# Page attention with keys turned by VectorE in 32x32 blocks, queries spread over blocks, and a shifted plan for the gate products

## The chip, the cores and the metric

The program runs on one core of one Trainium2 chip. The metric is the device time of one launch in microseconds (us); lower is better. Engines are called PE (matrix engine, with its weight loads PEld), DVE (VectorE), ACT (ScalarE), POOL (GpSimd) and SP (SyncE, which here only issues DMAs). All data are f32. The line numbers in rows of before are those of the kernel before.

## What is computed

One inference step of a one-layer hybrid decoder, for a prompt of 1024 rows and for 8 samples of 8 new rows each. The change touches the forgetting attention of the samples over their paged cache, and the order in which the gate products of the prompt are mixed with it and with the dilated attention of the samples.

```python
def fox_sample(q, k_new, v_new, logf_new, kv_past, logf_past):
    P = kv_past.shape[1]              # 2048 keys = 16 pages of 128, by page_table
    k_all = concat([kv_past[:, :, 0], k_new], axis=1)      # 8 heads of 64
    v_all = concat([kv_past[:, :, 1], v_new], axis=1)
    c = jnp.cumsum(concat([logf_past, logf_new], axis=1), axis=1)
    c_q = c[:, P:]
    s = jnp.einsum('bqhd,bkhd->bhqk', q, k_all) * (dh ** -0.5)
    s = s + c_q.transpose(0, 2, 1)[..., None] - c.transpose(0, 2, 1)[:, :, None, :]
    s = jnp.where(mask[None, None], s, -jnp.inf)           # causal among the 8 new keys
    p = jax.nn.softmax(s, axis=-1)
    return jnp.einsum('bhqk,bkhd->bqhd', p, v_all)

def mixer_merge(o_fox, o_dil, gate_fox, gate_dil, w_br_fox, w_br_dil, w_mix_out):
    y_fox = o_fox.reshape(B, S, W_FOX) @ w_br_fox
    y_dil = o_dil.reshape(B, S, W_DIL_OUT) @ w_br_dil
    merged = sigmoid(gate_fox) * y_fox + sigmoid(gate_dil) * y_dil
    return merged @ w_mix_out
```

## The kernel before

Each engine's instruction stream is merged from generators by `weave`: each generator yields a due time in the units of `PLAN`, and the one that is due first emits its next piece. So two numbers of `PLAN` per part set how densely its instructions stand among the others. The order is fixed when the program is built; on the chip each engine runs its own stream in that order and waits on semaphores.

The page stage of the samples (`fox` in `PLAN`) runs beside the gate products of the prompt. `gates_pe` emits, for 48 units, 8 matmuls at L2246 (w_in gate columns) and 4 or 2 at L2254 (the branch output), each with 352, 368 or 304 columns; ACT takes the tanh (L2284) and DVE multiplies and adds (L2299, L2302, L2305). One matmul of the code shows as two MATMUL instructions in the trace, except a transpose, which shows as one.

For each of 8 samples `paged` lists these events; `pages_pe`, `pages_act` and `pages_dve` emit each engine's share of them:

- **T**, 16 per sample: four PE transposes of 128x128 (L1599) of a page of keys (128 keys x 512) into a psum bank; DVE (L1658, odd pages) or ACT (L1665, even pages) copies the bank into `kts`.
- **S**, after each fourth page: four matmuls, 16 query rows (two heads by eight rows) x 512 keys (L1615). **N** is the same for the 64 new keys. **D**: DVE adds the bias and takes the maximum (L1702), after each S. **M**: DVE reduces five maxima (L1707), then ACT takes the exponentials of all 2112 columns at once with their sum (L1670).
- **P**, 5 per sample: PE transposes of the weights (L1624, 17 in all), DVE copies (L1717). **V**, 4 per sample: 16 matmuls (20 in the last) with 16 weight columns each (L1635). **O**: DVE scales (L1731), one PE transpose (L1642), DVE copies (L1735). P, V and O of a sample stand among the T and S of the next.

K pages are loaded by SP (`foxk_sp`, ring of 6), V pages by ACT's queue (`foxv_page_act`, ring of 8), 256 KB each into 128 partitions. Bias rows are spread by POOL's queue (`foxbias_pool`), four DMAs of 32 KB for each S. `foxprep` makes the bias rows ahead of the stage. The dilated attention of the samples (`dil`) follows, among the remaining gate products; it goes through the same `paged` functions. After it come the remaining gate units, the gates of the samples (`gs`) and the mix.

## Time and profile before

| what | value |
|---|---|
| time, three runs | 2615.91, 2620.23, 2621.1 us; median 2620.23 |
| profiled execution | 2616.37 us, its span 2614.6 us |
| page stage | 787.2 to about 1099 us of the span (312 us) |
| dilated samples | about 1099 to 1216 us |
| PE busy over the span | 2576.3 us (99%) |
| DVE, ACT, POOL busy | 1240.2, 515.1, 178.6 us |

The span is the stretch of the execution that the trace covers. A page of the profile lists busy time by engine, the span in 40 slices, DMA queues, the chain of work that ended last and the costliest groups; the trace behind it answers for any stretch. "x8" in a row counts instructions; "[3.87 <-DVE L356]" is the time an engine sat idle ahead of it and what ended that.

### The profile page before, as it was taken

Reading aid. Unit: us, or ns where it says so; the run is one execution under the profiler, and the core shown is the slowest. Engines: PE = TensorE matmul, PEld = TensorE weight load, DVE = VectorE, ACT = ScalarE, POOL = GpSimd, SP = SyncE. Lnnn points to the kernel's source line nnn. Section 1 sums busy time; section 2 is a strip of 40 time slices with the busy share of each in tenths; the row PEclk is TensorE's granted clock in tenths of the full one; section 3 lists DMA queues with packets and bytes.
Section 4 is the critical chain, followed back from the end, with each engine's and each line's share of the span. In section 5 each row is a group of like instructions: output and inputs, shape, how many; then the busy total and the mean of one; then the engine's idle time right before and its main releaser. Section 6 shows DMA issues by size and latency. Waiting matters only on the chain.

```text
span 2614.6 us, 38053 instructions
## 1 busy us (share of the span) xinstructions
PE 2576.3 (99%) x14402; PEld 1833.6 (70%) x14402; DVE 1240.2 (47%) x2999; ACT 515.1 (20%) x1127; POOL 178.6 (7%) x284
## 2 busy tenths in 40 slices
PE   8999999999999999999999999999999999999999
PEld 7766566666656666676445885558888888888887
DVE  2577553333253333353553443356666666644432
ACT  2233223222202222121011112311121212110002
POOL 1000002132202222000000000000000000000000
PEclk9999999999999999999999999999999999999999
DMA  5000202201118888786215004434543542163201
GB/s 199 16 11 12 64 4 63 64 20 38 31 39 258 249 268 266 229 272 221 101 49 213 33 18 149 152 82 137 176 144 124 164 148 68 33 203 94 67 31 69
DMA packets 208476, 299.24 MB, mean 114 GB/s; under 512 B 20941, under 2 KB 145246, under 8 KB 207254
## 3 DMA queue, kind: packets, MB, share of 16 engines
q1 hardware_dynamic: 149462, 192.47, 22.8%
q10 hardware_dynamic: 42976, 89.26, 10.6%
q0 software_dynamic: 15856, 15.07, 2.3%
q8 instruction: 116, 1.90, 0.3%
q14 instruction: 66, 0.54, 0.1%
HBM read 270.43 MB, written 65.71 MB: 129 GB/s over the span
## 4 chain that ended last, share of the span: by engine, by line
PE 95%; DMA 2%; DVE 1%; ACTq 1%; issue 1%; ACT 0%; SPq 0%; DVEq 0%
PE psum L3051 22%; PE psum L3433 11%; PE psum L1240 10%; PE psum L2246 8%; PE psum L2334 4%; PE psum L629 4%; PE psum L2733 4%; PE psum L1599 3%; PE psum L2435 3%; PE psum L2254 3%; PE psum L873 3%; PE psum L890 2%; PE psum L2711 2%; PE psum L1615 2%; PE psum L1635 2%; PE psum L901 1%
## 5 line engine op out<-in xcount | busy, mean ns | idle before, releaser
L3051 PE MATMUL psum<-arena 128*128 128x272 f32 x2464 | 568.0, 394 | 1.2 <-DVE arena L3125 1.2
L3051 PEld LDWEIGHTS psum<-arena 128*128 128x128 f32 x2464 | 470.0, 191 | 98.6 <-issue 1.3
L1240 PE MATMUL psum<-arena 128*128 128x512 f32 (+3 forms) x960 | 286.4, 460 | 3.4 <-DVE arena L738 3.4
L3433 PE MATMUL psum<-arena 128*128 128x256 f32 (+1 forms) x1584 | 288.1, 356 | 0.0
L2246 PE MATMUL psum<-arena 128*128 128x368 f32 (+1 forms) x768 | 279.1, 475 | 1.2 <-DVE arena L2182 0.6
L3433 PEld LDWEIGHTS psum<-arena 128*128 128x128 f32 (+1 forms) x1584 | 252.4, 178 | 34.7 <-issue 3.2
L1240 PEld LDWEIGHTS psum<-arena 128*128 128x128 f32 (+1 forms) x960 | 150.8, 180 | 93.6 <-issue 82.9
L3154 DVE TENSOR_TENSOR arena<-arena,psum 128x272 f32<-128x272 f32 (+2 forms) x330 | 111.6, 377 | 112.9 <-PE psum L3051 112.1
L2246 PEld LDWEIGHTS psum<-arena 128*128 128x128 f32 x768 | 127.8, 190 | 52.3 <-issue 14.8
L1599 PEld LDWEIGHTS psum<-arena 128*128 128x128 f32 x848 | 105.1, 141 | 69.2 <-issue 45.8
L3175 DVE SCALAR_TENSOR_TENSOR arena<-arena 128x1024 f32<-128x1024 f32 x88 | 113.1, 1285 | 52.6 <-ACT arena L3077 51.1
L1658 DVE COPY arena<-psum 128x512 f32<-128x512 f32 (+1 forms) x108 | 73.6, 681 | 128.1 <-PE psum L1599 127.9
L3075 ACT ACTIVATE arena<-arena 128x1024 f32<-128x1024 f32 x44 | 54.3, 1233 | 401.3 <-DVE arena L3154 401.3
L3545 DVE TENSOR_TENSOR arena<-arena,psum 128x256 f32<-128x256 f32 (+1 forms) x128 | 46.6, 401 | 178.9 <-PE psum L3433 178.8
L1599 PE MATMUL psum<-arena 128*128 128x128 f32 x848 | 127.4, 273 | 3.3 <-DMA arena<-in_cache_fox_kv 1.7
L2334 PE MATMUL psum<-arena 128*128 128x512 f32 x256 | 122.0, 596 | 0.0
L1665 ACT ACTIVATE arena<-psum 128x512 f32<-128x512 f32 (+1 forms) x108 | 63.6, 589 | 294.1 <-PE psum L1599 287.0
L629 PE MATMUL psum<-arena 128*128 128x272 f32 x448 | 117.4, 400 | 0.0
L2733 PE MATMUL psum<-arena 128*128 128x272 f32 x448 | 108.2, 392 | 0.0
L2254 PE MATMUL psum<-arena 128*128 128x352 f32 (+2 forms) x288 | 100.8, 457 | 0.0
L2435 PE MATMUL psum<-arena 128*128 128x512 f32 x224 | 98.0, 593 | 0.8 <-issue 0.8
L629 PEld LDWEIGHTS psum<-arena 128*128 128x128 f32 x448 | 79.6, 190 | 24.7 <-issue 12.1
(285 smaller groups left out, 2988.0 us busy)
## 6 DMA issues: line engine op xcount, KB each, us to landing
arena<-in_cache_fox_kv ACTq DMA_DIRECT2D x128, 256.0 KB, 4.7
arena<-in_cache_fox_kv SPq DMA_DIRECT2D x128, 256.0 KB, 5.0
out_win_s<-in_cache_win_kv ACTq DMA_DIRECT2D x8, 4080.0 KB, 15.1
arena<-in_w_up SPq DMA_DIRECT2D x44, 512.0 KB, 6.4
arena<-in_w_down SPq DMA_DIRECT2D x14, 1408.0 KB, 6.5
arena<-in_cache_win_kv SPq DMA_DIRECT2D x16, 1024.0 KB, 8.1
arena<-in_cache_mem_kv SPq DMA_DIRECT2D x16, 1024.0 KB, 6.2
out_y_p<-arena SPq DMA_DIRECT2D x20, 512.0 KB, 2.7
```

The source lines that it names most:

```text
L629: last = pe.matmul(banks[q % 3][:, 0:QT4], w, r, start=(k == 0), stop=(k == 3))
L1240: last = pe.matmul(banks[c0 // 512][p0:p0 + r, 0:n], xn_tile(k, g, t), wD[g][:, k, w0:w0 + n], start=(k == 0), stop=(k == KD - 1))
L1599: last = pe.transpose(a["turn"][n % 2][:, x * P:(x + 1) * P], k, ident)
L2246: last = pe.matmul(banks[0][:, 0:cw], w[:, k, :], xnT[:, k, c0:c0 + cw], start=(k == 0), stop=(k == KD - 1))
L2254: last = pe.matmul(banks[1][:, 0:pw], w[:, 8 + k, :], oT[:, k, c0:c0 + pw], start=(k == 0), stop=(k == kn - 1))
L2334: last = pe.matmul(banks[h], lhs(k)[:, t * P:(t + 1) * P], w[h][:, k, :], start=(k == 0), stop=(k == KD - 1))
L2435: last = pe.matmul(mix_out(u), merged[:, ks, tok + t * P:tok + (t + 1) * P][:, k, :], wm[side][:, ws, :][:, k, :], start=(k == 0), stop=(k ...
L2733: last = pe.matmul(query_bank(n), w[:, k, :], r[:, k, XT4 * p:XT4 * p + XT4], start=(k == 0), stop=(k == 3))
L3051: last = pe.matmul(bank_of(j, x, p), w[:, k, :], r[:, k, Q4 * p:Q4 * p + Q4], start=(k == 0), stop=(k == 3))
L3154: last = dve.tensor_tensor(dst, dst if base is None else view(base), view(bank), ALU.add)
L3175: dve.scalar_tensor_tensor(out=tp, in0=up[:, tap:tap + S], scalar=w, in1=tp, op0=ALU.mult, op1=ALU.add).then_inc(done, 1)
L3433: last = pe.matmul(down_out(u)[p0:p0 + r, 0:n], hT(f)[:, tok + t * P:tok + t * P + r], slot[slots[c]][:, f - fa, c0:c0 + n], start=(f == f ...
```

## The change

**Keys.** A page is no longer transposed by PE. DVE turns it with one instruction (L2110 of the kernel after): 128x512 as 16 x 16 blocks of 32x32, each turned in its place, from the landed page straight into `kts`. A key's 64 values then lie in two blocks of 32, and each partition group of 32 holds its own quarter of the keys. The queries are laid out to match (`q_blocks`, made by 16 DVE copies of 32 partitions per sample, `fox_query_blocks`), so that S for four pages is 16 matmuls with 32 query columns x 128 keys (L2017) in place of 4 with 16 x 512. N is 8 matmuls of 8x8.

**Softmax.** The scores of a sample fill two whole psum banks. D comes once, at the sample's end, as two 128x512 instructions (L2126) (two of 128x8 for N stand earlier); M is five small dependent DVE instructions (L2130 to L2142), since the four partition groups hold parts of one row; ACT takes the exponentials in four instructions (L2078). The sums need one PE matmul (L2046) and three DVE instructions (L2156 to L2160). P takes 10 PE transposes in 3 pieces, and 5 DVE copies.

**Values.** Since keys lie in groups by partition, a V page is loaded into 32 partitions with four keys each (32x4x512, L1867), four pages filling a tile; the ring is 3 tiles and a last one. V itself is the same 16 or 20 matmuls (L2060). The K ring is 5. Bias rows come by 64 DMAs of 64 KB instead of 128 of 32 KB.

**Plan.** `fox` ends at 1310 instead of 1275, `dil` runs over 1317 to 1425 instead of 1282 to 1418. By the two orders, 19 products of L2246's kind and 4 of L2254's kind stand between the first page work and the first dilated work that stood behind it before.

```diff
-    combine=(776, 860), ga=(715, 869), gm=(869, 1081), gb=(1081, 1446), foxprep=(765, 775), fox=(869, 1275), dilprep=(1278, 1280),
-    dil=(1282, 1418), gs=(1450, 1464), mix=(1464, 1576), nm=(1475, 1489), n2=(1554, 1608),
+    combine=(776, 860), ga=(715, 869), gm=(869, 1081), gb=(1081, 1446), foxprep=(765, 775), fox=(869, 1310), dilprep=(1313, 1315),
+    dil=(1317, 1425), gs=(1450, 1464), mix=(1464, 1576), nm=(1475, 1489), n2=(1554, 1608),
...
-        NKR, NVR = 6, 8
+        NKR, NVG = 5, 3
+        k_fox = [take(512, f0 + 512 * i) for i in range(NKR)]
+        v_fox = [take(2048, f0 + a).rearrange("p (i c) -> p i c", i=4) for a in (7680, 9728, 34848)]
+        v_last = take(2048, f0).rearrange("p (i c) -> p i c", i=4)
...
-                act.dma_start(place, page_rows(pid, 1)).then_inc(fv_in[n // 4 % 3][0], 16)
+                rows = slice(32 * (n % 4), 32 * (n % 4) + 32)
+                act.dma_start(v_place(g)[rows, :, :], page_rows(pid, 1).rearrange("(i c) f -> c i f", i=4)
+                              ).then_inc(fv_in[NVG if g == NVS - 1 else g % NVG][0], 16)
...
+        SLOTS = NB * NPG + 18
+        fox_events = [(n, "T", n // NPG, n % NPG) for n in range(NB * NPG)]
+        for b in range(NB):
+            fox_events += [(NPG * b + 4 * G + 4.5, "S", b, G) for G in range(4)]
+            fox_events += [(NPG * b + 5.5, "N", b, 0), (NPG * b + 6.0, "DN", b, 0), (NPG * b + 16.6, "D", b, 0),
+                           (NPG * b + 16.7, "M", b, 0), (NPG * b + 17.2, "W", b, 0)]
+            fox_events += [(NPG * (b + 1) + 2.2 + q, "P", b, q) for q in range(3)]
+            fox_events += [(NPG * (b + 1) + 5.2, "L", b, 0), (NPG * (b + 1) + 17.4, "O", b, 0)]
+            fox_events += [(NPG * (b + 1) + 4 * (q + 1) + 0.2, "V", b, q) for q in range(VP)]
...
+                    pe.wait_ge(*nth(pg_fox, "turned", NPG * b + 4 * i + 4))
+                    kt = kts_f[i % 2]
+                    for a in range(2):
+                        for x in range(2):
+                            for j in range(4):
+                                last = pe.matmul(banks[2 + a][32 * j:32 * j + 32, P * i:P * (i + 1)],
+                                                 q_blocks[b % 2][:, j, 2 * a + x, :, :], kt[:, 4 * j + 2 * a + x, :],
+                                                 start=(x == 0), stop=(x == 1))
...
+                elif what == "P":
+                    if i == 0:
+                        pe.wait_ge(*nth(pg_fox, "expd", 4 * (b + 1)))
+                        if b:
+                            pe.wait_ge(*nth(pg_fox, "taken", b))
...
+                if what == "T":
+                    n = NPG * b + i
+                    landed(dve, fk_in[n % NKR], n // NKR + 1)
+                    if n >= 8:
+                        dve.wait_ge(*nth(pg_fox, "scored", scores_of(*divmod(n // 4 - 2, 4))))
+                    dve.transpose(kts_f[i // 4 % 2][:, :, 32 * (i % 4):32 * (i % 4) + 32],
+                                  k_fox[n % NKR].rearrange("p (x c) -> p x c", c=32)).then_inc(s["turned"], 1)
...
+                elif what == "D":
+                    dve.wait_ge(*nth(pg_fox, "scored", 5 * (b + 1)))
...
+                    for a in range(2):
+                        dve.wait_ge(s_bias[a], 64 * (b + 1))
+                        dve.tensor_tensor_reduce(s_fox[b % 2][:, a, :], banks[2 + a], bias_f[:, a, :], 1.0, NEG, ALU.add, ALU.max,
+                                                 max_f[:, a:a + 1]).then_inc(s["drained"], 1)
```

Three places show the new order. The first is PE's stream at the end of the second sample, from its last scores to the first transposes of its weights (L1615/L2017 scores, L1635/L2060 values, L1642/L2065 and L1624/L2040 transposes, L2246/L2254 and L2400/L2408 gates). Before:

```order
L1635 MATMUL psum<-arena 16x128 [waits ring_landed6,pages_p_kept,foxbias_vn_clear,foxbias_vn_in]
L1635 MATMUL psum<-arena 16x128 x19
L2246 MATMUL psum<-arena 128x368 x4
L1599 MATMUL psum<-arena 128x128 [waits pages_kept_odd,ring_landed3]
L1599 MATMUL psum<-arena 128x128 x3
L2246 MATMUL psum<-arena 128x368
L1642 MATMUL psum<-arena 128x128 [waits pages_p_kept,pages_scaled]
L2254 MATMUL psum<-arena 128x368 [waits gates_gated]
L1599 MATMUL psum<-arena 128x128 [waits pages_kept_even,ring_landed4]
L1599 MATMUL psum<-arena 128x128 x3
L2254 MATMUL psum<-arena 128x368
L1624 MATMUL psum<-arena 128x128 [waits pages_taken,pages_expd]
```

After, the same place of PE's stream:

```order
L2060 MATMUL psum<-arena 16x128 x19
L2017 MATMUL psum<-arena 32x128 [waits pages_turned]
L2017 MATMUL psum<-arena 32x128 x15
L2400 MATMUL psum<-arena 128x368
L2408 MATMUL psum<-arena 128x304 [waits gates_gated]
L2065 MATMUL psum<-arena 128x128 [waits pages_p_kept,pages_scaled]
L2408 MATMUL psum<-arena 128x304 x2
L2040 MATMUL psum<-arena 128x128 [waits pages_taken,pages_expd]
```

Before, the values of the sample ahead, seven gate products, two pages of keys and O stood between the last scores and P; now four gate products (one gate, three branch) and O do, and the values stand ahead of the scores.

The second place is DVE's stream at the same point. Before:

```order
L1702 ISA arena<-psum,arena 128x512 [waits fox_bias_rows_spread1,pages_scored]
L1702 ISA arena 128x1
L1702 ISA arena<-psum,arena 128x64 [waits pages_scored]
L1702 ISA arena 128x1
L1707 TENSOR_REDUCE arena<-arena 128x1 [waits pages_drained]
L1731 TENSOR_SCALAR arena<-psum,arena 128x128 [waits pages_mixed,pages_inverted]
```

After:

```order
L2126 ISA arena<-psum,arena 128x512 [waits fox_bias_rows_spread1]
L2126 ISA arena 128x1
L2130 TENSOR_TENSOR arena<-arena 128x2 [waits pages_drained]
L2132 STREAM_TRANSPOSE arena<-arena 128x32 [waits pages_maxed]
L2134 TENSOR_REDUCE arena<-arena 128x8 [waits pages_maxed]
L2137 COPY arena<-arena 128x32 [waits pages_maxed]
L2142 STREAM_TRANSPOSE arena<-arena 128x32 [waits pages_expd,pages_maxed]
L2110 STREAM_TRANSPOSE arena<-arena 128x16x32 [waits pages_scored,ring_landed3]
L2085 COPY arena<-arena 32x4x8 x16
L2170 COPY arena<-psum 64x4x8 [waits pages_o_turned]
```

One reduction has become five dependent steps, and a page turn and 16 query copies stand ahead of the O copies (L2170), for which P waits as well ("taken").

The third place is PE's stream inside a sample, from one S to the next. Before:

```order
L1599 MATMUL psum<-arena 128x128 [waits pages_kept_even,ring_landed4]
L1599 MATMUL psum<-arena 128x128 x3
L2246 MATMUL psum<-arena 128x352
L1615 MATMUL psum<-arena 16x512 [waits pages_kept_even,pages_kept_odd]
L1615 MATMUL psum<-arena 16x512 x3
```

After, from one S to the next (the pages' turns are DVE's):

```order
L2017 MATMUL psum<-arena 32x128 x15
L2400 MATMUL psum<-arena 128x368 x2
L2408 MATMUL psum<-arena 128x368 [waits gates_gated]
L2408 MATMUL psum<-arena 128x368 x3
L2400 MATMUL psum<-arena 128x368 [waits gates_opened]
L2400 MATMUL psum<-arena 128x368
L2017 MATMUL psum<-arena 32x128 [waits pages_turned]
L2017 MATMUL psum<-arena 32x128 x15
```

The four transposes ahead of each gate product are gone from PE; only gate products, S and (behind a sample's first pieces) P and V are left.

## Rows read from the trace of the kernel before

**Rows 1.** Page of the profile: PE busy and DMA share in 40 slices, in tenths.
```profile
PE   8999999999999999999999999999999999999999
...
DMA  5000202201118888786215004434543542163201
```
**Rows 2.** Windows: stretch, its length, busy by engine, PEclk, DMA share, GB/s.
```profile
787.00:1099.00 312.00, 307.40 (x2613) 199.38 (x2613) 108.96 (x263) 66.67 (x113) 66.36 (x120) 1.00 0.86 258
1099.00:1229.00 130.00, 126.79 (x1435) 89.05 (x1434) 61.06 (x176) 26.65 (x59) 0.00 (x0) 1.00 0.74 234
```
**Rows 3.** Timeline of PE inside a sample: start, length, engine, line.
```profile
905.72 0.60 PE L1599 MATMUL psum<-arena 128*128 128x128 f32 x4
906.16 0.78 PE L2246 MATMUL psum<-arena 128*128 128x368 f32 x2
906.87 1.05 PE L1615 MATMUL psum<-arena 128*16 128x512 f32 x8
907.74 1.06 PE L1635 MATMUL psum<-arena 128*16 128x128 f32 x32
908.73 0.58 PE L2246 MATMUL psum<-arena 128*128 128x368 f32 x1
```
**Rows 4.** Timelines of PE, DVE and ACT at a sample's end.
```profile
958.58 1.16 PE L1615 MATMUL psum<-arena 128*16 128x512 f32 x16
959.56 1.27 PE L1635 MATMUL psum<-arena 128*16 128x128 f32 x40
...
966.00 0.49 PE L1624 MATMUL psum<-arena 128*128 128x128 f32 x3
...
959.70 0.69 DVE L1702 CUSTOM_DVE_ANT_0 arena<-psum,arena 128x512 f32<-128x512 f32 x1 [1.95 <-PE psum L1615]
...
962.90 0.19 ACT L1670 ACTIVATION_READ_ACCUMULATOR arena<-arena 128x1 f32 x1
```
**Rows 5.** DVE and ACT by line and shape: busy, mean ns of one.
```profile
L1658 DVE COPY arena<-psum 128x512 f32<-128x512 f32 x64 | 44.3, 691 | 78.4 <-PE psum L1599 78.4
L1702 DVE CUSTOM_DVE_ANT_0 arena<-psum,arena 128x512 f32<-128x512 f32 x32 | 22.1, 692 | 64.4 <-PE psum L1615 64.4
L1707 DVE TENSOR_REDUCE arena<-arena 128x1 f32<-128x5 f32 x8 | 1.3, 158 | 0.2
...
L3164 DVE COPY arena<-arena 128x16 f32<-128x16 f32 x44 | 7.7, 176 | 1.5
...
L1665 ACT ACTIVATE arena<-psum 128x512 f32<-128x512 f32 x64 | 38.2, 598 | 176.5 <-PE psum L1599 169.4 <-issue 3.9 <-PE psum L1615 3.2
...
L330 ACT ACTIVATE arena<-arena 128x1 f32<-128x1 f32 x26 | 7.7, 295 | 0.7
```
**Rows 6.** PE's waits, 787 to 1099: us in total, times, longest.
```profile
PE psum L1599 <- DMA arena<-in_cache_fox_kv: 1.7, 4, 0.6
```
**Rows 7.** DMA queues, 787 to 1099: packets, MB, share of 16 engines.
```profile
q10 hardware_dynamic: 30536, 39.03, 40.7%
q1 hardware_dynamic: 22149, 37.05, 37.3%
q0 software_dynamic: 9600, 3.99, 7.6%
```
**Rows 8.** Windows: a store from 64 partitions alone, then traffic over 128.
```profile
1385.00:1386.00 1.00, 1.00 (x3) 0.38 (x2) 0.00 (x0) 0.00 (x0) 0.00 (x0) 1.00 0.94 201
1568.00:1569.00 1.00, 1.00 (x8) 0.90 (x7) 0.63 (x2) 0.19 (x1) 0.00 (x0) 1.00 1.04 408
```
**Rows 9.** Windows around a wait of PE for 3.87 us, and the wait.
```profile
1258.73 0.66 PE L371 MATMUL psum<-arena 128*128 128x128 f32 x4 [3.87 <-DVE arena L356]
...
1258.00:1262.00 4.00, 3.27 (x14) 1.63 (x16) 3.97 (x7) 1.03 (x3) 0.00 (x0) 0.76 0.69 257
1262.00:1266.00 4.00, 4.00 (x18) 1.14 (x16) 1.21 (x3) 0.00 (x0) 0.00 (x0) 0.82 0.00 0
```
**Rows 10.** PE's waits, 1099 to 1230.
```profile
PE psum L1635 <- DMA arena<-in_cache_win_kv: 1.3, 1, 1.3
```

More of the change, by code:

```diff
@@ L1773, in build @@
         s_bias = [sem(f"fox_bias_rows_spread{g}") for g in range(2)]
-        page_in = ring([-(-(NB * NPG - i) // NKR) for i in range(NKR)] + [-(-(NB * NPG // 4 - i) // 3) * 4 for i in range(3)])
+        page_in = ring([-(-(NB * NPG - i) // NKR) for i in range(NKR)] + [-(-(NB * NPG // 4 - 1 - i) // NVG) * 4 for i in range(NVG)] + [4])
+        s_fox_sums = sem("fox_weights_summed")
         fk_in, fv_in = page_in[0:NKR], page_in[NKR:]
@@ L1946, in foxprep_act @@
             act.wait_ge(fb["summed"], 1)
-            act.activation(biasT[0:SM, 1024:2048], psum[0:SM, 5 * 512:7 * 512], ACT.Copy).then_inc(fb["rows_act"], 1)
+            for dst, src in bias_rows(1):
+                last = act.activation(dst, src, ACT.Copy)
+            last.then_inc(fb["rows_act"], 1)
         def lf_turn_at(n):
@@ L2008, in foxpages_act @@
             act.wait_ge(cb["second"], 4)
-            yield from pages_act(act, pg_fox)
+            for b in range(NB):
+                yield fox_due["M", b, 0]
+                act.wait_ge(*nth(pg_fox, "maxed", 5 * (b + 1)))
+                if b:
+                    act.wait_ge(s_fox_sums, b)
+                for x in range(4):
+                    a = x % 2
+                    p = s_fox[b % 2][:, a, :] if x < 2 else n_fox[b % 2][:, a, SM:SM + NS]
+                    act.activation(p, p, ACT.Exp, bias=low_f[:, a:a + 1], accum_out=sum_f[:, x:x + 1]
+                                   ).then_inc(pg_fox["s"]["expd"], 1)
```

297 lines of the change are left out of this document (200 added, 97 removed).

## The prediction

> **What bounds the kernel now.** The page comes first: PE is busy in 0.9 or more of nearly every slice, and the DMA share is high (0.8 and more) only in the slices around the page stage [rows 1]. So the whole kernel is PE's stream, and a change pays where it takes work from PE, unless PE then waits. The windows of the two stages say how near that is: in the page stage PE is busy 307.4 of 312 us, DVE 109, ACT 67, and the DMA engines 0.86 of the time, which is 268 us; in the dilated stage 126.8 of 130 us with a DMA share of 0.74 [rows 2]. The reader is to see two things. DVE has 200 us free, room for the turns of the keys. And the transfers stand only 44 us behind PE. PE's waits in the stage are small, of which K pages 1.7 us [rows 6].
>
> The time is summed against the profiled execution, 2616.4 us (span 2614.6 and 1.8 around it). It lies 3.8 under the median, 2620.2; I don't correct for that, and it is inside the spread of the three runs.
>
> **The change, part by part.**
>
> *Turns leave PE.* A page's four transposes take 905.72 to 906.16, 0.44 us [rows 3]. 8 x 16 pages: 128 x 0.44 = **-56.3**. P has 10 transposes instead of 17 per sample: 56 x 0.11 = **-6.2**. All of it lay on the path, since nothing else held PE.
>
> *Scores in blocks.* S for four pages was 8 instructions in 0.87 us (906.87 to 907.74); now it is 32 instructions, with a quarter of the columns and twice the weights. The nearest row is V, also 32 instructions of 128 columns in four column groups: 0.99 us [rows 3]. At V's pace S costs 0.12 more, 32 times +4. From above: half of a transpose's 0.11 per instruction gives 1.7 us, +27. S loads 32 weight columns each time where V loads 16, so I take 1.09, near V: **+7**. N goes from 8 to 16 instructions: 24 pieces with the last S took 0.98 (958.58 to 959.56) [rows 4], so N was 0.11; at V's 31 ns, 16 are 0.5: +3. The row sums are 8 matmuls and changes of shape: +2. Changes between 32-column and full matmuls stand at other places, some are more: +3. Together **+8** (3 to 14). The K waits of the first pages [rows 6] become DVE's: **-2**. Subtotal -49.
>
> *Gates moved.* 19 products at about 0.62 us and 4 at about 0.57 move into the page stage: 14 us there, and 14 less behind. Alone they change nothing. But they matter twice: the page stage's transfers get 14 us more, and the dilated stage, with 11 of them gone, gets thinner cover. There V waited 1.3 us for a window's transfer once [rows 10]; the same transfers in a stage of 119 us would have a share of 0.74 x 130 / 119 = 0.81, still under the 0.86 at which the page stage hardly waits. **+2** (0 to 6).
>
> *The end of a sample.* This is the new wait. Before, D followed each S, and at the end one D, N's D, one reduction and one exponential remained: from the end of S at 959.56 to the end of the sum at 963.09, 3.5 us. P came at 966.00, behind V, gate products, two pages of keys and O [rows 4]: 6.4 us of cover, no wait. After, the order puts four gate products and O there, 4 x 0.58 + 0.11 = 2.4 us [rows 3]. The chain is longer: two D at 0.69, five dependent small DVE steps in place of one of 0.16 (I take 0.24 with their handing over, 1.2), four exponentials: two near the 0.6 of a 128x512 copy by ACT, two near the 0.3 of a 128x1, each with 0.19 for its sum [rows 4, 5], 2.6. With 0.2 for starts: 5.4 us. P also waits for O's copies, which stand on DVE behind D, M, a page turn (0.65) and 16 query copies (0.1 each where they overlap, 0.18 by their row [rows 5]): about as late. The wait is 5.4 - 2.4 = 3.0 us, 8 times **+24**. Bounds: 2 us each if the small steps overlap better (16); 4.5 if copies and handing over go by their full rows (36). Behind the waiting P on PE are only gate products that could have run: nothing else fills it.
>
> *The clock.* Behind one wait of 3.87 us the granted clock of PE was 0.76 and 0.82 in two windows of 4 us [rows 9], 1.7 us lost; in the page stage, whose listed waits for K are at most 0.6, it stays 1.00 [rows 2, 6]. For waits of 3 us I take half of that, 8 x 0.9 = **+7** (0 to 14).
>
> *DVE's new load.* No row shows a block transpose. The nearest are the 128x512 instructions: 0.69 us [rows 5]. 128 x 0.69 = 88; 64 copies (44) and 16 D (11) go; query copies 13 to 23 and M, sums and the like 12 come. DVE goes from 109 to about 175 of 310 us, hidden behind PE. If a turn took twice that, 1.4 us, DVE would stand at 265 and S would wait now and then; +5 to +15. The Trainium skill ("Vector Engine (DVE) Microarchitecture Reference", on the reshape front-end) has a transpose pass one element per cycle and lane, which for 512 elements would be near the short value; no run here shows it yet, and the sum takes none of it. ACT loses 64 copies and gains small ones; it is far from the path. The bias DMAs keep their bytes; the prep copies gate nothing that PE waits for at that point: 0.
>
> *V pages into 32 partitions.* ACT's queue moved 39.0 MB in 40.7% of 312 us, [rows 7], so a page of 0.262 MB took 0.85 us of all engines. Into 32 partitions no row exists. From below: the same, 0. From above: the nearest store from 64 partitions went at 201 GB/s with a share of 0.94, where traffic over 128 partitions reached 408 at 1.04 [rows 8]; at 214 GB/s a page costs 1.22 us, 128 x 0.37 = +47 us of DMA time, to 315 us. 32 partitions could be worse: 1.3 us, 325. By my sum the stage would last 312 + 14 - 49 + 24 + 7 = 308 us. A free stage would then hide everything up to 1.16 us a page. The price in between I set at **+8**, for waits of single V tiles with a ring of three. The Trainium skill ("SBUF — State Buffer", on the DMA port swizzle) speaks against this change: partitions 0 to 31 reach half of the ports, with 189 GB/s measured. Row 8's 201 GB/s from 64 partitions agrees in kind; by that rule a page would take 1.39 us and the stage 335 us or more.
>
> Sum: -56.3 - 6.2 + 7 + 8 - 2 + 2 + 24 + 7 + 8 = **-8.5**, so **2608 us**.
>
> **The rivals.**
>
> *A, the forecast:* PE's gain of 49 us is mostly returned by eight waits at the sample ends and a slower clock behind them. 2598 to 2615.
>
> *B, the ends overlap:* the wait is 1.5 us each (12), the clock stays, transfers are hidden: -49 + 12 + 2 = -35, 2582. With half of A's clock loss 2586. For it: the page stage's PE shows no clock loss with short waits, and DVE's small steps may take less than 0.24. Against it: the order leaves 2.4 us for two D and all of the rest, and D, M and the exponentials depend on one another.
>
> *C, slower: transfers become the bound.* Mechanism: V pages into 32 partitions hold the engines 1.3 us instead of 0.85, 268 + 57 = 325 us of DMA time, and rings that are one page shorter for K and coarser for V keep the share at 0.97: the stage lasts 335 us instead of 316, **2627** (2617 to 2636). It decides from about 1.16 us a page on, where the DMA time passes 308. For it: rows 8 and the small reserve of 44 us. Against it: the store row is of another direction and 64 partitions, K pages and weights go on over all 128, and V pages of a tile go to different partitions. It would be PE waiting for V (L2060), and DVE for K in its turns.
>
> *D, no change:* S at 1.4 us (+17 instead of +7) with the rest as forecast, 2618.
>
> **How the numbers follow.** A 0.42, B 0.20, C 0.28, D 0.10. What a measurement of this kernel tells from no change is 0.2%, 5.2 us about 2620.2. Faster (under 2615): most of A and all of B, a little of D: 0.58. Slower (over 2625.4): most of C, 0.22, and an A with long waits: 0.25. Same: 0.17. The likeliest case gives the time, 2608. The range goes from B's 2582 to near the end of C, 2634.
>
> **What would show it.** PE's waits by line: L2040 <- ACT L2078 or DVE L2170, 8 times near 3 us (A), or 1.5 (B). Granted clock in the page stage: 0.95 to 0.98 (A), 1.00 (B). S: start to next start 1.09 us. The stage's length: 316 us (A), 335 (C). DMA share 0.9 (A), near 1 (C), and q10's share above 55% for the same bytes in C. L2110's mean: 0.69 or less. The dilated stage: 119 to 121 us. The forecast is wrong if V's loads hold PE (C), if a turn on DVE is twice its price, or if the small steps of M take 0.5 us each.

## The result

The changed kernel is slower: 2636.4 us (median of five runs, 2629.4 to 2638.7) against 2620.5 (five runs, 2615.9 to 2621.9). The ratio is 1.0058, with a 95% interval of 1.0042 to 1.0075. The profiled execution took 2638.7 us with a span of 2636.9, against 2616.4 and 2614.6. The forecast was 2608 with a range to 2634, so the measured time lies beyond the range; the rival with the transfers as the bound stood at 2627.

The page of the kernel after, PE busy, granted clock and DMA share in 40 slices, answers to [rows 1]:

```profile
PE   8999999999998888899999999999999999999999
...
PEclk9999999999999989999999999999999999999999
DMA  5000201201129999977405204433544452153101
```

Beyond the first slice, PE is under 0.9 in five slices, which is the page stage, and there the DMA share is 0.9 or more in each. The windows say it in numbers (stretch, length, busy by engine, PEclk, DMA share, GB/s), the kernel after, the page stage and then three stretches of it, beside [rows 2]:

```profile
787.00:1106.00 319.00, 267.97 (x2733) 169.03 (x2732) 163.08 (x463) 28.29 (x96) 32.18 (x56) 0.92 1.04 238
...
907.00:947.00 40.00, 32.84 (x357) 21.15 (x356) 20.07 (x59) 3.03 (x10) 4.59 (x8) 0.92 1.07 247
...
1107.00:1147.00 40.00, 39.80 (x343) 26.15 (x341) 15.39 (x37) 5.22 (x12) 0.00 (x0) 0.99 0.76 196
```

The share of the DMA engines went from 0.86 to 1.04, and the rate from 258 down to 238 GB/s: busier, and moving less. (The share adds up the time that packets took over the 16 engines; it can come out above 1.) PE is busy 84% of the time instead of 98.5%, and its granted clock is 0.92 on average instead of 1.00. The first transposes of the dilated samples show where the time came from. They stood at 1102.3 us and now at 1134.7, 32.4 later, of which 14 are the gate products that were moved; the last stage ahead of the mix (L2435, now L2589) starts at 1264.7 instead of 1240.9, 23.8 later. So the pages lost 18 us beyond the moved work, and the dilated stage gave back 8.6 of the 14.

PE's waits in the kernel after, 787 to 1130 (in total, times, longest), beside [rows 6]:

```profile
PE psum L2040 <- DVE arena L2170: 21.8, 5, 4.4
PE psum L2400 <- ACT arena L2438: 14.7, 5, 4.7
PE psum L2040 <- ACT arena L2078: 7.0, 3, 2.5
PE psum L2060 <- DMA arena<-in_cache_fox_kv: 4.7, 2, 2.8
PE psum L2017 <- DVE arena L2110: 2.9, 1, 2.9
```

The eight sample ends (L2040, the P transposes) cost 28.8 us. Besides these there is a wait that the prediction didn't have: gate products (L2400) wait for ACT's tanh of the gate before them. The queues, 787 to 1106 (packets, MB, share of 16 engines), beside [rows 7]:

```profile
q10 hardware_dynamic: 28361, 36.76, 52.0%
q1 hardware_dynamic: 20069, 35.08, 44.7%
q0 software_dynamic: 4480, 3.70, 6.8%
```

By queue q10, a V page of 0.262 MB costs 0.520 x 319 / 36.76 x 0.262 = 1.18 us of all engines, against 0.85. This is an estimate: the queue also carries a few weight loads, and they are taken at the same price. K pages, whose loads weren't changed, went from 0.82 to 1.07 us (q1). Both share the engines, so the price is best read over all queues.

How a slow transfer gets to the tanh shows in the timelines of ACT (with its queue, ACTq) and of PE over one stretch of the kernel after. First ACT, then PE:

```profile
912.99 9.69 ACTq L1867 DMA_DIRECT2D arena<-in_cache_fox_kv  x4
922.78 0.46 ACT L2438 ACTIVATE arena<-psum 128x352 f32<-128x352 f32 x1 [16.42 <-issue]
```

```profile
917.91 2.63 PE L2408 MATMUL psum<-arena 128*128 128x352 f32 x8
923.29 3.44 PE L2400 MATMUL psum<-arena 128*128 128x368 f32 x5 [2.75 <-ACT arena L2438]
```

ACT issues the V pages itself. The median of such an issue is 0.33 us; four of them took 9.7 us here with the register work between them, 6.5 of it in the first alone. The tanh stands behind them in ACT's stream, and PE waited 2.75 us for it. I take it that the queue ahead of that issue was full; no view shows how full a queue is. What the traces show is that the longest of the 128 issues took 1.9 us in the kernel before and 6.5 in the kernel after.

### The profile page after: what moved, and what is told of

Its sections match the earlier page's. It is cut to its first block, busy times and chain, and to the rows that moved or that the text cites. A ratio compares the mean times of both kernels' runs of the same rounds, so it can differ in the third digit from the quotient of the medians.

```text
span 2636.9 us, 38565 instructions
## 1 busy us (share of the span) xinstructions
PE 2551.2 (97%) x14684; PEld 1812.3 (69%) x14684; DVE 1302.5 (49%) x3233; ACT 478.5 (18%) x1118; POOL 144.6 (5%) x220
## 4 chain that ended last, share of the span: by engine, by line
PE 91%; DMA 3%; ACTq 3%; DVE 2%; issue 1%; ACT 1%; SPq 0%; DVEq 0%
PE psum L3205 22%; PE psum L3587 11%; PE psum L1246 10%; PE psum L2400 7%; PE psum L2488 4%; PE psum L635 4%; PE psum L2887 4%; PE psum L2589 3%; PE psum L879 3%; PE psum L2408 3%; PE psum L896 2%; PE psum L2865 2%; PE psum L907 1%; DMA arena<-in_cache_fox_kv 1%; PE psum L1605 1%; PE psum L443 1%
## 5 line engine op out<-in xcount | busy, mean ns | idle before, releaser
L2400 PE MATMUL psum<-arena 128*128 128x368 f32 (+1 forms) x768 | 285.0, 503 | 15.4 <-ACT arena L2438 15.2
L2400 PEld LDWEIGHTS psum<-arena 128*128 128x128 f32 x768 | 143.2, 202 | 95.5 <-issue 25.6
L2110 DVE STREAM_TRANSPOSE arena<-arena 128x512 f32<-128x512 f32 x128 | 88.5, 701 | 76.9 <-DMA arena<-in_cache_fox_kv 76.6
L2589 PE MATMUL psum<-arena 128*128 128x512 f32 x224 | 99.6, 601 | 0.8 <-issue 0.8
L2408 PE MATMUL psum<-arena 128*128 128x352 f32 (+2 forms) x288 | 100.3, 470 | 0.0
L930 ACT ACTIVATE arena<-arena 128x256 f32<-128x256 f32 (+7 forms) x96 | 65.2, 680 | 152.6 <-DVE arena L956 151.3
L956 DVE CUSTOM_DVE_ANT_0 arena<-psum,arena 128x512 f32<-128x512 f32 (+3 forms) x128 | 65.2, 537 | 53.9 <-PE psum L879 53.4
```

Source lines behind the costliest of these rows:

```text
L2110: dve.transpose(kts_f[i // 4 % 2][:, :, 32 * (i % 4):32 * (i % 4) + 32], k_fox[n % NKR].rearrange("p (x c) -> p x c", c=32)).then_inc(s["t ...
L2400: last = pe.matmul(banks[0][:, 0:cw], w[:, k, :], xnT[:, k, c0:c0 + cw], start=(k == 0), stop=(k == KD - 1))
L2408: last = pe.matmul(banks[1][:, 0:pw], w[:, 8 + k, :], oT[:, k, c0:c0 + pw], start=(k == 0), stop=(k == kn - 1))
L2589: last = pe.matmul(mix_out(u), merged[:, ks, tok + t * P:tok + (t + 1) * P][:, k, :], wm[side][:, ws, :][:, k, :], start=(k == 0), stop=(k ...
```

## The experiments

Theory T: the V pages, which now land in 32 partitions each, hold the DMA engines longer; the page stage is paced by its transfers, and what PE saved returns as waits and as a lower clock. Rival R: the waits at the eight sample ends, which the change made itself, are the cause. All ratios are against runs of the kernel before on the same chip.

### V pages over 128 partitions

```diff
-                act.dma_start(v_place(g)[rows, :, :], page_rows(pid, 1).rearrange("(i c) f -> c i f", i=4)
+                act.dma_start(v_place(g)[:, n % 4, :], page_rows(pid, 1)
```

> The kernel after, but each V page is loaded over all 128 partitions (its key c in partition c) instead of 32 partitions with four keys each; same bytes, same issues, same waits. The weights then meet other keys' values, so the sample outputs of the page attention are not the right ones; all instructions are the same. Theory T (transfers into 32 partitions are the bound): a V page takes about 0.85 us of the 16 engines again instead of 1.18, K pages come down with it, the DMA share of the page stage falls from 1.04 to about 0.9, ACT's queue is no longer held in its issues, the waits of PE for the gates' tanh (15 us) and for V (5 us) go, and the granted clock of the stage rises from 0.92 to about 0.96: 2605 to 2614 us. Rival R (the waits at the eight sample ends are the cause, 29 us): they stay, and the time stays above 2628.

Measured: ratio 0.9971 (0.9961 to 0.9982), 2613.3 us, or 23 us less than the kernel after by the two ratios. Its window, then the waits of PE (787 to 1145), then its queues (787 to 1106):

```profile
787.00:1106.00 319.00, 287.80 (x2966) 184.00 (x2964) 169.09 (x485) 30.25 (x102) 32.08 (x56) 0.95 0.82 253
```

```profile
PE psum L2040 <- DVE arena L2170: 21.8, 5, 4.4
PE psum L2040 <- ACT arena L2078: 7.0, 3, 2.5
PE psum L2017 <- DVE arena L2110: 1.8, 1, 1.8
```

```profile
q10 hardware_dynamic: 31653, 39.62, 38.7%
q1 hardware_dynamic: 21887, 36.79, 34.5%
```

A V page is back at 0.82 us, a K page at 0.78, the share at 0.82. The waits for the tanh and for V are gone. The sample ends stand exactly as they did, 28.8 us. So T holds for 23 us, and R can't be the cause of the loss against the kernel before; but R's waits are real, and what they cost is the next question. The longest issue of a V page is down from 6.5 to 1.5 us. The K ring of five and the V ring of three tiles are the same in this kernel, so neither is what costs the 23 us.

### The sample ends, while the transfers pace the stage

```diff
-            fox_events += [(NPG * (b + 1) + 2.2 + q, "P", b, q) for q in range(3)]
+            fox_events += [(NPG * (b + 1) + 3.1 + q, "P", b, q) for q in range(3)]
```

> The kernel after with P of a sample 0.9 slots later, which puts two more gate products between the last scores and P. Rival R: about 1.2 us less of waiting at each of seven sample ends and a better clock, 2620 to 2627. Theory T: PE waits less there, but the page stage is paced by its transfers, and the waits come back as waits for V, K or the tanh: 2631 to 2637.

Measured: 1.0114 (1.0097 to 1.0131), 2648.4 us. That is above both expectations. The waits at the ends fell from 28.8 to 17.6 us, as wanted, and others took their place: 23.2 us for the tanh and its neighbour, 9.0 for V. The dilated samples begin at 1136.1 us, 1.4 later than in the kernel after. Then their last V waited 3.7 us for its window, instead of 2.7. So the profiled execution lost most of its 7 us behind the page stage, not in it.

```diff
-                           (NPG * b + 16.7, "M", b, 0), (NPG * b + 17.2, "W", b, 0)]
+                           (NPG * b + 16.7, "M", b, 0), (NPG * b + 22.4, "W", b, 0)]
```

> The kernel after with the 16 query copies of a sample (W, 3.0 us on DVE in its trace) moved from ahead of the O copies to the middle of the next sample. PE waited for the O copies at five sample ends, up to 4.4 us; now the exponentials end last there, some 2 us earlier. Rival R: 8 x 1.5 to 2 us less, 2617 to 2624. Theory T: 2630 to 2637.

Measured: 1.0077 (1.0052 to 1.0101), 2640.7 us, above both expectations, though not apart from the kernel after's 1.0058. Its five runs spread over 2630.7 to 2646.8, and the profiled one took 2643.7. The waits at the ends fell to 20.2 us and the dilated samples began at 1126.4, 8.3 us sooner; yet the stage ahead of the mix began at 1269.3 instead of 1264.7, later. The timeline of PE there, and then the windows over it, tell why (this kernel; the kernel after has the same 96 matmuls of L2422 in 10.90 us):

```profile
1236.38 3.04 PE L1641 MATMUL psum<-arena 128*16 128x128 f32 x56 [3.91 <-DMA arena<-in_cache_win_kv]
...
1250.13 18.30 PE L2422 MATMUL psum<-arena 128*128 128x64 f32 x96 [0.83 <-DVE arena L2456]
```

```profile
1236.00:1240.00 4.00, 3.62 (x58) 2.48 (x58) 0.42 (x2) 0.00 (x0) 0.00 (x0) 0.61 0.00 0
1240.00:1250.00 10.00, 9.01 (x30) 5.30 (x29) 2.42 (x8) 1.01 (x3) 0.00 (x0) 1.00 0.77 282
1250.00:1268.00 18.00, 17.87 (x95) 17.90 (x96) 1.07 (x2) 0.00 (x0) 0.00 (x0) 0.58 0.67 252
```

PE reached the last V of the dilated samples earlier than its window's transfer, waited 3.9 us, ran at a granted clock of 0.61 behind it, and later had L2422's products at 0.58, the lower of the two levels (1.2 of 2.4 GHz) for most of them. What was gained in the pages was lost to a transfer and the clock 110 us later. So the pages did get shorter without any help for the transfers, which theory T, taken strictly, does not allow. I can name the wait, but not why the clock fell again at 1250, after 10 us at 1.00 and a wait of only 0.83; the kernel after has the same wait there without the fall. It isn't this kernel's alone: the same 96 matmuls took 16.7 us in the run with more gate products below and 19.9 in the one with all edits, with a wait for weights of 0.7 and 2.3 us in their midst, and 10.9 in every other kernel. The cause stays open.

### V issues from SP's queue

```diff
-                  foxprep_sp(sp), foxk_sp(sp), dilprep_sp(sp), dilk_sp(sp), dilv_sp(sp),
+                  foxprep_sp(sp), foxk_sp(sp), foxv_page_act(sp), dilprep_sp(sp), dilk_sp(sp), dilv_sp(sp),
...
-                  in_turn(att_act(act, att_x), xpages_act(act)), gates_load_act(act), foxv_page_act(act))
+                  in_turn(att_act(act, att_x), xpages_act(act)), gates_load_act(act))
```

> The kernel after with the V page loads issued from SP's queue instead of ACT's; same transfers, still 32 partitions. In the kernel after ACT's issues of V pages take up to 9 us in a row while ACT's tanh for the gates is behind them. If that queue block is what costs, the 15 us of waits for the tanh go and the time is 2615 to 2622. If the transfers themselves are the bound (theory T), the DMA share stays at 1.04 or more and most of the 15 us returns elsewhere: 2628 to 2637.

Measured: 1.0217 (1.0200 to 1.0234), 2676.8 us, far worse than either expectation. The waits for the tanh are gone, as both had it, but S now waits 47.6 us for turns of keys (L2017 <- L2110, ten times, up to 14.1): the K pages landed late. SP's own waits (787 to 1150) say that its V loads hardly ever waited for a free tile:

```profile
SPq L1839 <- DVE arena L2110: 59.2, 54, 4.6
SPq L1867 <- PE psum L2060: 0.7, 1, 0.7
```

A K page now shares one queue and one issuing engine with the V pages, and its median from issue to landing went from 9.3 to 11.5 us. The share was 1.01 at 214 GB/s. The transfers are as slow as before, so the held issues on ACT are one way in which they hurt. But moving them changed the order of the transfers too, and this run can't price the held issues alone.

### Halves and quarters in the kernel before

```diff
-                act.dma_start(place, page_rows(pid, 1)).then_inc(fv_in[n // 4 % 3][0], 16)
+                for x in range(4):
+                    act.dma_start(place[32 * x:32 * x + 32, :], page_rows(pid, 1)[32 * x:32 * x + 32, :]
+                                  ).then_inc(fv_in[n // 4 % 3][0], 16)
```

> The kernel before, with each V page loaded by four DMAs of 32 partitions (64 KB each) in place of one over 128; all data lands where it did, nothing else changes. Theory T (a transfer into 32 partitions holds the 16 engines longer): 1.1 to 1.2 us of all engines per V page instead of 0.85, the DMA share of the page stage goes from 0.86 to 1.0, PE begins to wait for pages, and the clock falls below 1.00: 2630 to 2650. If the 32 partitions are not the cause (but, say, the four rows that one partition takes): share 0.86 and 2617 to 2624. A confound: ACT's queue issues 512 instead of 128 times, some 100 us more on an engine that is busy 67 of 312 us.

Measured: 1.0535 (1.0518 to 1.0553), 2757.1 us, but by the confound, not by T: ACT's key copies came late (L1599 <- L1665, 68.1 us, 21 times) and the DMA share fell to 0.67. A V page cost 0.307 x 312 / 26.04 x 0.262 = 0.96 us, with engines that were a third idle. This run says little of T.

The same with two DMAs of 64 partitions:

```diff
-                act.dma_start(place, page_rows(pid, 1)).then_inc(fv_in[n // 4 % 3][0], 16)
+                for x in range(2):
+                    act.dma_start(place[64 * x:64 * x + 64, :], page_rows(pid, 1)[64 * x:64 * x + 64, :]
+                                  ).then_inc(fv_in[n // 4 % 3][0], 16)
```

> The kernel before with each V page as two DMAs of 64 partitions (128 KB); 256 issues. The run with four DMAs of 32 partitions was disturbed by ACT's issues (ACT's key copies came late, 68 us of waits), and its V pages cost 0.96 us of all engines. With half the issues: if the reached half of the partitions sets the price, V pages cost 0.95 us or more and the time is 2625 to 2660, part of it by ACT; if only 32 partitions with four rows each are dear, 0.85 us and 2618 to 2630.

Measured: 1.0195 (1.0167 to 1.0223), 2670.4 us, above the 2660 that was the most expected, again partly by ACT (25.7 us for its key copies). Its queues, though, are as full as in the kernel after (the window, then the queues, of the kernel before with halves, 787 to 1106):

```profile
787.00:1106.00 319.00, 287.00 (x2317) 181.45 (x2316) 99.42 (x236) 62.13 (x107) 66.21 (x120) 0.96 0.99 224
```

```profile
q10 hardware_dynamic: 27396, 33.55, 47.7%
q1 hardware_dynamic: 18549, 33.53, 42.4%
```

A V page costs 0.477 x 319 / 33.55 x 0.262 = 1.19 us, a K page 1.06, the same as the 1.18 and 1.07 of the kernel after. No other part of the change is in this kernel: no turned keys, no groups of four rows. So it is the reach of one transfer over the partitions that costs, and 64 partitions are no better than 32. By itself this run leaves a rival: its DMAs are also half as large, and no run split a page over all 128 partitions. But the kernel after against the one with V over 128 partitions has DMAs of one size, and the price moved there as well; the reach is what the two pairs have in common. The Trainium skill ("SBUF — State Buffer", on the DMA port swizzle) has this rule, with the reason that partitions 0 to 63 reach the same half of the ports as 0 to 31; the trace agrees in kind. Its 196 GB/s for one transfer of 1 MiB into partitions 0 to 63 would make 1.34 us a page, an estimate; the 1.19 measured beside K loads over all partitions is less.

### Pages of both halves alternating

```diff
-            for n in range(NB * NPG):
-                g = n // 4
+            for m in range(NB * NPG):
+                g, n = m // 4, m // 4 * 4 + (0, 2, 1, 3)[m % 4]
```

> The kernel after with the four V pages of a tile issued in the order of partition groups 0, 2, 1, 3 instead of 0, 1, 2, 3: the same 128 issues and places, but pages of the lower and of the upper 64 partitions alternate. If pages in flight to different halves overlap, the price of a V page falls below 1.18 us of all engines and the DMA share of the page stage below 1.04, 2620 to 2632. If each page holds the engines by itself: no change, 2632 to 2640.

Measured, with the issue order of a tile's pages 0, 2, 1, 3: 1.0053 (1.0034 to 1.0071), share 1.04 at 245 GB/s, a V page 1.14 us by q10. The interval contains the kernel after's ratio. The price is a little lower, as the first expectation had it, and the share is not.

For each pair of pages (groups x and x + 2 of a tile), four DMAs of two rows each:

```diff
+                for h in range(2):
+                    for y in range(2):
+                        i = x + 2 * y
+                        rows = slice(32 * i, 32 * i + 32)
+                        act.dma_start(v_place(g)[rows, 2 * h:2 * h + 2, :],
+                                      page_rows(pids[y], 1).rearrange("(i c) f -> c i f", i=4)[:, 2 * h:2 * h + 2, :]
```

> The kernel after with each V page as two DMAs of two rows (128 KB), alternating between a page of the lower and one of the upper 64 partitions; 256 issues instead of 128. Finer alternation than by whole pages: if overlap of the halves is what is to be had, a page costs 0.95 to 1.05 us, the stage's DMA share 0.95, 2612 to 2628. If not, the added issues on ACT's queue (some 0.4 us each, 50 us) only hold up the tanh more: 2636 to 2650.

Measured, with half pages alternating: 1.0075 (1.0050 to 1.0100), share 1.01 at 246 GB/s, a V page 1.09 us by q10, and longer waits for the tanh behind 256 issues. Transfers to different halves don't add up to a full one in this kernel, whatever their order. The same page of the Trainium skill says so of two concurrent transfers, one from partition 0 and one from partition 64 (6% more than one alone); here the rate rose from 238 to 246, 3%.

### The plan

```diff
-    combine=(776, 860), ga=(715, 869), gm=(869, 1081), gb=(1081, 1446), foxprep=(765, 775), fox=(869, 1310), dilprep=(1313, 1315),
-    dil=(1317, 1425), gs=(1450, 1464), mix=(1464, 1576), nm=(1475, 1489), n2=(1554, 1608),
+    combine=(776, 860), ga=(715, 869), gm=(869, 1081), gb=(1081, 1446), foxprep=(765, 775), fox=(869, 1275), dilprep=(1278, 1280),
+    dil=(1282, 1418), gs=(1450, 1464), mix=(1464, 1576), nm=(1475, 1489), n2=(1554, 1608),
```

> The kernel after with fox, dilprep and dil of PLAN as before (1275, 1278 to 1280, 1282 to 1418): about 14 us of gate products go back behind the page stage. Theory T: the page stage is as long as its transfers, so it hardly shortens (0 to 5 us) while 14 us of products are added behind: 2642 to 2652. Rival R (PE's own work and waits set the stage): the move is neutral, 2634 to 2638.

Measured, the kernel after with the old plan: 1.0089 (1.0072 to 1.0106), 0.3% or 8 us slower than with the new one, at the edge of what two intervals can tell. The dilated samples begin at 1125.6 instead of 1134.7, 9 us sooner with 14 us less work ahead of them. The 2640.7 us lie between the two expectations.

The same lines the other way round, in the kernel before:

```diff
-    dil=(1282, 1418),
+    dil=(1317, 1425),
```

> The kernel before with fox, dilprep and dil of PLAN as in the kernel after: the plan alone. PE is busy 98.5% of the page stage, so the moved 14 us of products lengthen it and shorten what follows by the same: 2618 to 2624. If the thinner cover of the dilated samples costs (V waits for a window's transfer there, 1.3 us before, with a fall of the clock behind), 2624 to 2632.

Measured, the kernel before with the new plan: 1.0010 (1.0000 to 1.0020), 3.5 us by the medians and 5 at most. Less its waits, the page stage lasts 323.9 us instead of 309.7, so 14 us of products were moved, as reckoned. The plan is all but neutral where PE paces the stage. Where the transfers do, the pair of runs points to a gain of part of its length, as if products filled waits; at the edge of the intervals this isn't shown.

### The sample ends, with the transfers relieved

Two kernels put the edits of the sample ends on the one with V over 128 partitions, whose page outputs are not the right ones. The first has the query copies alone:

```diff
-                act.dma_start(v_place(g)[rows, :, :], page_rows(pid, 1).rearrange("(i c) f -> c i f", i=4)
+                act.dma_start(v_place(g)[:, n % 4, :], page_rows(pid, 1)
...
-                           (NPG * b + 16.7, "M", b, 0), (NPG * b + 17.2, "W", b, 0)]
+                           (NPG * b + 16.7, "M", b, 0), (NPG * b + 22.4, "W", b, 0)]
```

> The kernel with V pages over 128 partitions (sample outputs of the page attention not the right ones) and the query copies in mid-sample; P as in the kernel after. It divides the 20 us between the run with V over 128 partitions and the one with both edits at the sample ends. The copies alone should bring the wait at each end from about 4.4 us down to about 2.5, as they did with V into 32 partitions: 2598 to 2606.

Measured: 0.9939 (0.9919 to 0.9958), 2596.5 us, just under the expectation, with waits at the ends of 19.4 us and a clock of 0.98.

The second has P later as well:

```diff
-            fox_events += [(NPG * (b + 1) + 2.2 + q, "P", b, q) for q in range(3)]
+            fox_events += [(NPG * (b + 1) + 3.1 + q, "P", b, q) for q in range(3)]
```

> The kernel with V pages over 128 partitions (sample outputs of the page attention not the right ones, as in the run with V pages over 128 partitions alone), with the query copies in mid-sample and P 0.9 slots later. With the transfers relieved (share 0.82), theory T says that the waits at the sample ends now count in full: their 29 us shrink to some 5 to 8 and the clock of the stage comes back to 0.98 or more, 2582 to 2594, where the same two edits alone gave +12 and +4 us to the kernel with V pages into 32 partitions. If something else holds the stage: 2605 or more.

Measured: 0.9908 (0.9884 to 0.9933), 2592.8 us. The waits of PE (787 to 1106), then the window of this kernel:

```profile
PE psum L2040 <- ACT arena L2078: 7.9, 6, 1.5
PE psum L2400 <- ACT arena L2440: 6.6, 4, 2.6
PE psum L2017 <- DVE arena L2110: 2.4, 3, 1.8
```

```profile
787.00:1106.00 319.00, 300.53 (x3242) 192.95 (x3241) 182.57 (x518) 36.86 (x115) 32.09 (x56) 0.99 0.88 276
```

The two edits that gave nothing, or a loss, while the transfers were slow are worth 0.63% here, 16 us by the difference of ratios 0.9971 and 0.9908. How they share it isn't told: the ratios say half each, but the intervals of the two kernels overlap, and their profiled executions have the same span. The stages of the profiled executions say more (pages from 787 us to the first transpose of the dilated samples, then to L2435 or L2589, in us):

| kernel | pages | dilated samples | span |
|---|---|---|---|
| before | 315.3 | 138.6 | 2614.6 |
| before, new plan | 327.0 | 130.5 | 2617.5 |
| after | 347.7 | 129.9 | 2636.9 |
| after, P later | 349.1 | 133.1 | 2644.1 |
| after, query copies later | 339.4 | 142.9 | 2641.8 |
| V over 128 partitions | 317.0 | 133.2 | 2612.2 |
| and query copies later | 299.1 | 131.1 | 2591.8 |
| and P later | 292.6 | 137.2 | 2591.7 |

With slow transfers the query copies shorten the pages by 8.3 us, and P later lengthens them by 1.4; with the transfers relieved the same edits give 17.9 and 6.5. So what these waits are worth depends on what else bounds the stage, and part of it is then lost in the dilated samples: nearly all of P's 6.5 us in these two executions.

### More gate products among the pages, and all edits together

```diff
-    combine=(776, 860), ga=(715, 869), gm=(869, 1081), gb=(1081, 1446), foxprep=(765, 775), fox=(869, 1310), dilprep=(1313, 1315),
-    dil=(1317, 1425), gs=(1450, 1464), mix=(1464, 1576), nm=(1475, 1489), n2=(1554, 1608),
+    combine=(776, 860), ga=(715, 869), gm=(869, 1081), gb=(1081, 1446), foxprep=(765, 775), fox=(869, 1350), dilprep=(1353, 1355),
+    dil=(1357, 1438), gs=(1450, 1464), mix=(1464, 1576), nm=(1475, 1489), n2=(1554, 1608),
```

> The kernel after with fox to 1350, dilprep 1353 to 1355 and dil 1357 to 1438 in PLAN: about 18 more gate products (11 us) among the pages and as many fewer behind. Going from the old plan to the one of the kernel after put 14 us there and gave 0.3%. If the stage is still paced by its transfers (share 1.04, PE busy 268 of 319 us), the 11 us go in at a third of their length: 2626 to 2634. If PE's waits at the sample ends and the clock pace it, the move is neutral, 2634 to 2640; if the dilated samples run short of cover, 2638 to 2650 with longer waits for window transfers.

Measured: 1.0070 (1.0052 to 1.0088), 2631.8 us; the share stays 1.04. That is where the first expectation had it, but it is not apart from the kernel after's 1.0058.

The last kernel has this plan, the alternating page order, the query copies later and P later:

```diff
+                g, n = m // 4, m // 4 * 4 + (0, 2, 1, 3)[m % 4]
...
+                           (NPG * b + 16.7, "M", b, 0), (NPG * b + 22.4, "W", b, 0)]
+            fox_events += [(NPG * (b + 1) + 3.1 + q, "P", b, q) for q in range(3)]
```

> The kernel after with everything that the runs so far point to and that keeps the result: V pages issued by alternating halves, query copies in mid-sample, P 0.9 slots later, and the plan with 11 us more of gate products among the pages. If the transfers leave any room: 2612 to 2626, which could beat the kernel before. If theory T is the whole of it: 2628 to 2645, since none of the four shortens the transfers.

Measured: 1.0033 (1.0011 to 1.0055), 2621.7 us. It is the best kernel with V pages into 32 partitions and the full result, some 0.25% under the kernel after, and it doesn't beat the kernel before. Its waits at the ends are 10.3 us and the clock 0.95, but the tanh is still waited for 18.1 us and the share is 1.04 at 249 GB/s.

The time lies in the range for transfers that leave some room, 2612 to 2626, and not in the one for theory T as the whole of it. The pages lasted 333.5 us, 14.2 less than in the kernel after, with some 11 us more of products among them and the share unchanged. So a share of 1.04 was no floor under the stage in this trace: that the transfers alone set its length isn't borne out, and what stands is that loads into 32 partitions cost 23 us. Of its span, 9 us more than in the kernel after went to the 96 matmuls of L2422, 2.3 as a wait for weights and the rest at the lower clock.

## Why the prediction was wrong, step by step

The account of the page stage, from 787 us to the first transpose of the dilated samples, by PE's listed waits in it and the mean granted clock (of 787 to 1106, which is near it):

| kernel | length | waits | clock | rest x clock |
|---|---|---|---|---|
| after | 347.7 | 51.3 | 0.92 | 273 |
| V over 128 partitions | 317.0 | 31.1 | 0.95 | 272 |
| and query copies later | 299.1 | 20.7 | 0.98 | 273 |
| and P later | 292.6 | 17.1 | 0.99 | 273 |

"Rest" is length less waits. The last column is PE's own work at full clock. It is 272 to 273 in all four. The kernel before, reckoned in the same way, has 315.3 us less 5.7 of waits, 310 at clock 1.00; by the prediction's terms it should be 310 + 14 - 47.5 = 276.5 (the -2 for K waits is no work of PE and is left out). **The subtotal of -49 was right** to 4 us: turns, P, scores, new keys and sums together. Of its parts, S is 0.99 us from start to start at clock 1.00 where I took 1.09, 3 us over the 32 times, which is most of the difference, as these lines of PE in the kernel after show (870.69 to 871.68):

```profile
869.81 1.07 PE L2060 MATMUL psum<-arena 128*16 128x128 f32 x32
...
870.69 1.06 PE L2017 MATMUL psum<-arena 128*32 128x128 f32 x32
...
871.68 1.45 PE L2400 MATMUL psum<-arena 128*128 128x352 f32 x4
```

**DVE's turn** was right: 0.70 us (128 in 88.5 us), against 0.69 taken, and DVE, busy 163 us, hid it. The agreement with the Trainium skill's one element per cycle and lane ("Vector Engine (DVE) Microarchitecture Reference", on the reshape front-end) is loose, for a plain 128x512 copy takes as long [rows 5]. **Gates moved**: right, all but neutral by themselves (3.5 us in the kernel before).

**The sample ends** had the right mechanism and too small a size. Predicted 3.0 us each, 24 in all; measured 28.8, up to 4.4. The step that failed here, the smaller of the two, is the price of the query copies, 0.1 us each "where they overlap". They don't. DVE at the end of the third sample in the kernel after, with the O copies and PE behind them:

```profile
896.95 0.69 DVE L2126 CUSTOM_DVE_ANT_0 arena<-psum,arena 128x512 f32<-128x512 f32 x1 [1.42 <-PE psum L2017]
...
899.20 0.21 DVE L2142 STREAM_TRANSPOSE arena<-arena 128x32 f32<-128x32 f32 x1
...
899.92 2.97 DVE L2085 COPY arena<-arena 32x32 f32<-32x32 f32 x16
...
902.93 0.39 DVE L2170 COPY arena<-psum 64x32 f32<-64x32 f32 x2
...
903.47 1.09 PE L2040 MATMUL psum<-arena 128*128 128x128 f32 x4 [4.42 <-DVE arena L2170]
```

Sixteen copies took 2.97 us, so 0.19 each. M took 1.1 us (898.30 to 899.41), as forecast. PE's cover ended at 903.47 - 4.42 = 899.05, 2.2 us behind the last scores (896.81), also as forecast. The chain through the copies was 6.7 us, not 5.4.

**The clock** was the right sign and undersized. By the table it cost about 14 us with V over 128 partitions (0.05 x 286) where 7 was taken, with the bound at 14; in the kernel after, with more waits, it is 24 (0.08 x 296). With these two terms corrected, and the +8 for transfers left out, the forecast would be 2608 - 8 + 5 + 7 = 2612; the kernel with V over 128 partitions measured 2613. That they meet so closely is in part luck: its dilated stage gave back 5.4 us of the 14 where the forecast had 12, and its pages were about as much shorter than these terms make them.

**V pages into 32 partitions** is the step on which the prediction fell. It took +8 for it. The measured difference is 31 us in the page stage (347.7 against 317.0: 20 of waits, 10 of clock) and 23 in the whole. I had its price per page right from the 64-partition store [rows 8], 1.22 estimated and 1.18 measured, and the point from which it decides, 1.16. The error was to put the value in between, by hand, when the estimate from the row was already beyond the point; and to count only V. K pages cost 0.25 us more as well, beside them on the same engines. So the DMA time of the stage, 0.85 x 315 = 268 us before, was 1.01 x 347.7 = 351, where the sum's upper end had 325. Rival C named the right cause, at 2627. What it lacked was the way by ACT's queue to the tanh (15 us of waits) and the clock behind all waits; its own signs came only in part, with PE waiting 4.7 us for V and q10's share at 52% where it asked for over 55.

**The dilated stage** cost 5 us (8.6 given back of 14) where 2 was taken and 6 was the bound: its last V waited 2.7 us for a window instead of 1.3 [rows 10]. It goes with the plan and not with the page work: the kernel before with the new plan gave back 8.1 of the 14, with a wait of 2.4.

## What to carry to other kernels

Price a transfer by how much of the partitions one DMA reaches, with the number of a row in hand, and if that price passes the point where the stage's DMA time exceeds its compute time, take the DMA bound as the forecast and not as a surcharge. A stage that takes work off its busiest engine needs its transfers checked first: here PE had 49 us to win, and the transfers were 44 us behind it. What removing a wait of PE is worth depends on what stands behind it: the same two edits were worth 16 us together with the transfers relieved, and without that one gave nothing and the other a loss of 12 us by the medians. And look at the stages behind the one that was changed: the query copies gained 8.3 us in the pages and lost 13 in the dilated samples.

## What the runs showed of the hardware

- Loads into 32 or 64 partitions took 1.18 and 1.19 us of all 16 engines for 256 KB at a DMA share of 1.04 and 0.99 (kernel after; before with halves), and 0.82 to 0.85 over 128 partitions. Loads over 128 partitions beside the narrow ones rose from about 0.8 to 1.07 and 1.06.
- Narrow loads to alternating halves of the partitions took 1.14 us, and 1.09 with half pages; at a share of 0.67, loads into 32 partitions took 0.96.
- An issue of a V page on ACT's queue took 0.33 us by its median and up to 6.5 in the kernel after, up to 1.5 with V over 128 partitions; the engine's own instructions stand behind it.
- Small copies of 32 partitions on DVE, one after the other and independent, took 0.19 us each.
- Behind waits of 3.9 to 4.4 us PE's granted clock was 0.61 to 0.82 in the next 4 to 8 us (0.76 and 0.82 in the kernel before, 0.73 after, 0.61 with query copies later). The 96 matmuls of L2422 had 0.58 behind a wait of 0.83 us with query copies later, and 1.00 behind the same wait in the kernel after; this isn't explained.
